# An encoder layer on eight cores: where attention's denominators are added up, and when x's second half is asked for

**Profiler page.** The page is one execution under the profiler, slowest core; times in us unless marked ns, Lnnn a source line. Parts: engine busy times, 40 slices in busy tenths (PEclk is TensorE's granted clock), DMA queues, the critical chain, the costliest instruction groups (busy, mean ns, idle before and its releaser), DMA issues.

```text
span 2923.4 us, 47476 instructions; the slowest of 8 cores (2920.0 to 2923.4 us)
## 1 busy us (share of the span) xinstructions
PE 2884.7 (99%) x14660; PEld 1301.0 (45%) x14660; DVE 1424.6 (49%) x2311; ACT 1173.6 (40%) x1846; POOL 500.8 (17%) x479
## 2 busy tenths in 40 slices
PE   6999999999999999999999999999999999999998
PEld 2444454444444444444445444444444444444443
DVE  3445535453444456554453546555445355545346
ACT  3122366643656552321136664321114667431113
POOL 0012100332132321310010032320010123220001
PEclk9999999999999999999999999999999999999999
DMA  8983531263465536222222112522222221133222
GB/s 186 235 175 103 123 102 60 74 143 108 102 152 123 116 99 219 87 74 82 84 73 73 65 59 73 202 73 80 80 80 73 73 65 58 67 94 124 78 80 94
DMA packets 83326, 300.37 MB, mean 103 GB/s; under 512 B 9744, under 2 KB 9744, under 8 KB 82832
## 3 DMA queue, kind: packets, MB, share of 16 engines
q1 hardware_dynamic: 61216, 218.16, 22.7%
q0 software_dynamic: 21872, 79.18, 13.7%
HBM read 282.62 MB, written 68.68 MB: 120 GB/s over the span
## 4 chain that ended last, share of the span: by engine, by line
PE 90%; ACT 5%; issue 3%; DMA 1%; DVE 1%; POOL 0%; ACTq 0%; SPq 0%; DVEq 0%; POOLq 0%
PE ps L701 42%; PE ps L717 21%; PE ps L833 7%; PE ps L856 4%; PE ps L841 3%; PE ps L872 3%; PE ps L775 2%; PE ps L761 2%; PE ps L795 2%; PE ps L749 2%; ACT sb_hrs L1046 2%; ACT sb_hrs L1043 2%; DMA sb_h<-x 1%; PE ps L877 1%; PE ps L806 1%
## 5 line engine op out<-in xcount | busy, mean ns | idle before, releaser
L701 PE MATMUL ps<-sb_xn,sb_ring 128*128 128x512 bf16 x5632 | 1252.6, 380 | 12.2 <-DVE sb_xn L1126 6.7
L701 PEld LDWEIGHTS ps<-sb_xn,sb_ring 128*128 128x128 bf16 x5632 | 539.8, 98 | 680.4 <-issue 52.8
L717 PE MATMUL ps<-sb_act,sb_ring 128*128 128x512 bf16 x2816 | 626.8, 379 | 0.0
L968 ACT ACTIVATE sb_th<-ps 128x512 f32<-128x512 f32 x224 | 133.7, 597 | 755.5 <-PE ps L701 755.4
L717 PEld LDWEIGHTS ps<-sb_act,sb_ring 128*128 128x128 bf16 x2816 | 269.7, 98 | 328.6 <-issue 10.9
L1195 DVE SCALAR_TENSOR_TENSOR sb_h<-ps,sb_h 128x512 f32<-128x512 f32 x384 | 265.0, 691 | 285.0 <-PE ps L717 284.3
L1151 DVE SCALAR_TENSOR_TENSOR sb_wg<-sb_th,ps 128x512 bf16<-128x512 f32 x224 | 154.1, 688 | 400.4 <-ACT sb_th L968 400.4
L554 POOL TENSOR_TENSOR sb_rstd<-sb_rstd,sb_P 128x512 f32<-128x512 f32 x144 | 188.3, 1318 | 682.8 <-ACT sb_P L927 682.8
L1067 ACT ACTIVATE sb_P<-ps 128x1024 bf16<-128x1024 f32 (+1 forms) x208 | 207.2, 996 | 217.4 <-PE ps L775 213.7
L833 PE MATMUL ps<-sb_xn,sb_ring 128*128 128x512 bf16 x1024 | 231.4, 379 | 0.1
L749 PE MATMUL ps<-sb_xn,sb_ring 128*128 128x512 bf16 x832 | 195.9, 379 | 0.0
(11 more groups left out here) (81 smaller groups left out, 2388.5 us busy)
## 6 DMA issues: line engine op xcount, KB each, us to landing
sb_ring<-wb SPq DMA_DIRECT2D x297, 512.0 KB, 3.3
sb_ring<-w POOLq DMA_DIRECT2D x99, 512.0 KB, 6.2
wb<-sb_ring SPq DMA_DIRECT2D x99, 512.0 KB, 5.1
out<-sb_h POOLq DMA_DIRECT2D x24, 512.0 KB, 3.4
sb_h<-x SPq DMA_DIRECT2D x16, 512.0 KB, 16.1
sb_h<-x POOLq DMA_DIRECT2D x16, 512.0 KB, 6.4
out<-sb_h POOLq DMA_DIRECT2D x16, 256.0 KB, 2.3
sb_ring<-p POOLq DMA_DIRECT2D x4, 512.0 KB, 5.6
```

The lines of the kernel that those rows point to most:

```text
L701: mm = pe.matmul(b, lhsT=r[:, e, k, :], rhs=xn[n % 2][:, k, slab(s)], start=(k == 0), stop=(k == 7))
L717: mm = pe.matmul(b, lhsT=r[:, m % 2, c, :], rhs=act_b[:, 2 * c + s, :], start=(c == 0), stop=(c == nch - 1))
L968: act.activation(out=take_th(i % 2, s_wg, i + 1), in_=ps[2 * (i % 2)], func=AF.Tanh, scale=0.5).then_inc(s_th, 1)
```

**Starting point.**

| | us |
|---|---|
| time, median of 3 runs (lowest, highest) | 2923.83 (2922.78, 2924.12) |
| the profiled execution: its own time | 2924.41 |
| the profiled execution: span of its slowest core | 2923.4 |
| TensorE busy (matmuls) in that span | 2884.7 (99%) |
| VectorE busy | 1424.6 (49%) |
| ScalarE busy | 1173.6 (40%) |
| GpSimd busy | 500.8 (17%) |

**Task.**

```python
h = h + 0.5 * swiglu_ffn(rms_norm(h), w_gu1, w_down1)
u = rms_norm(h)
qa, ka, va, qb, kb, vb = split(u @ w_in)          # q and k are RMS-normed per head
ya = attention_A(qa, ka, va)   # 8 heads, own chunk of 64 and 8 chunks before, relative bias
yb = attention_B(qb, kb, vb)   # 8 q heads, 2 kv heads, own chunk and 2 before, ALiBi, sinks
# one chunk of queries:
scores = q @ k.T * dh ** -0.5 + bias              # masked outside the band
probs  = softmax(scores)       # B: with one sink logit more in the denominator
out    = probs @ v
h = h + (sigmoid(u @ wga) * (ya @ w_A) + sigmoid(u @ wgb) * (yb @ w_B)) @ w_out
h = h + 0.5 * swiglu_ffn(rms_norm(h), w_gu2, w_down2)
h = h + sigmoid(rms_norm(h) @ w_pg) * (p @ w_pe)
```

**Patch.** Three things. At the start, x's second half is asked for right behind the first, without waiting for the first to land; GpSimd asks for two units of weights, not four, before the second half has landed, and does so when the third quarter of x's first half, not the first, is there; TensorE does two, not three, chunks of the first slab before the second slab's, and squares and sums of the second slab's norm come in the first two groups. In attention, GpSimd adds up all fills of every pair, and the ones-product is one per pair and head over that total. The second fill's weighted sums are now a slot later in every pair and the first fill's too; the ones-product and ScalarE's Ln and Exp stand one slot behind the pair's last sums, and VectorE's `outputs` two slots behind them.

```diff
 def gu_order(n, w, T):
-        order[:6] = [(c, s) for s in range(2) for c in range(3)]
+        order[:4] = [(c, s) for s in range(2) for c in range(2)]
...
-ROW_SUMS = ([], [(False, 0, 512, 0)], [(False, 0, 384, 0), (True, 0, 128, 384)],
-            [(False, 384, 512, 384), (True, 128, 512, 0)], [])
+def row_sums_of(gs):
+    if gs > 0:
+        a = [[],
+             [(False, 0, 512, ("P", 0), 0)],
+             [(False, 0, 384, "acc", 0), (False, 0, 128, "acc", 384)],
+             [(False, 128, 512, "acc", 0), (False, 384, 512, "acc", 384)],
+             [(True, 256, 512, "acc", 0), (True, 0, 256, "acc", 256)]]
+        b = [[],
+             [(True, 128, 384, ("P", 128), 0), (True, 384, 512, ("P", 384), 256),
+              (True, 0, 128, ("P", 0), 384)]]
+    else:
+        a = [[],
+             [(True, 0, 128, ("P", 0), None), (False, 128, 512, ("P", 128), 0),
+              (False, 384, 512, "acc", 384)],
+             [(True, 256, 512, "acc", 0), (True, 128, 256, "acc", None)]]
+        b = [[],
+             [(True, 128, 384, ("P", 128), 0), (True, 384, 512, ("P", 384), 256),
+              (True, 0, 128, ("P", 0), None)]]
+    return a, b
...
 def attention_slots(n):
-    sums = [[] for _ in range(len(fs) + 3)]
+    sums = [[] for _ in range(len(fs) + 4)]
     for k, f in enumerate(fs):
-        sums[k + (3 if FILLS[f]["first"] else 2)].append(f)
+        sums[k + max(2, 4 - FILLS[f]["i"])].append(f)
...
 def sp_program(sp):
-        sp.wait_ge(s_x[0][6], 16)
         for k in range(0, 8, 2):
             sp.dma_start(out=h[0][:, k:k + 2, slab(1)], in_=x_d[0, :, k:k + 2, slab(1)]
...
 def pool_program(pool):
-                if final and f >= 5:
-                    pool.wait_ge(s_av, LAST_FILL[x["pair"] - 1] + 1)
+                if final and x["pair"] > 0:
+                    pool.wait_ge(s_dsum, x["pair"])
...
-        pool.wait_ge(s_x[0][0], 16)
-        casts_until(3)
-        pool.wait_ge(s_xs[6], 16)
+        pool.wait_ge(s_x[0][4], 16)
+        casts_until(1)
+        pool.wait_ge(s_xs[4], 16)
         casts_until(NSLOT - 1)
...
 def pe_program(pe):            # in weighted
-                take(D_BANK, s_yln, x["pair"] + 1)
...
-                if x["added"] and not x["last"]:
-                    continue
-                if x["added"] and j == 0:
-                    pe.wait_ge(s_rs, x["rs"])
-                    for e in range(2):
-                        pe.matmul(ps[D_BANK][64 * e:64 * e + 64, :], lhsT=ones_bf[:, 0:64], rhs=sq[e],
-                                  start=True, stop=False, skip_group_check=True)
-                for e in range(2):
-                    mm = pe.matmul(ps[D_BANK][64 * e:64 * e + 64, q0:q1], lhsT=ones_bf[:, 0:64],
-                                   rhs=P[f % NP][:, e, at:at + q1 - q0], start=start, stop=stop,
-                                   skip_group_check=True)
             mm.then_inc(s_av, 1)
+
+        def row_sums(g):
+            pe.wait_ge(s_rs, FILLS[LAST_FILL[g]]["rs"])
+            b = take(D_BANK, s_yln, g + 1)
+            for e in range(2):
+                mm = pe.matmul(b[64 * e:64 * e + 64, :], lhsT=ones_bf[:, 0:64], rhs=sq[e],
+                               start=True, stop=True)
+            mm.then_inc(s_dsum, 1)
...
         def attend(n, beat):   # PE
+                if k > 0:
+                    for f in sums[k - 1]:
+                        if FILLS[f]["last"]:
+                            row_sums(FILLS[f]["pair"])
                 for f in sums[k]:
                     weighted(f)
...
         def attend(n, beat):   # ACT
-                for f in sums[k]:
-                    if FILLS[f]["last"]:
-                        denominators(FILLS[f]["pair"])
+                if k > 0:
+                    for f in sums[k - 1]:
+                        if FILLS[f]["last"]:
+                            denominators(FILLS[f]["pair"])
...
         def denominators(g):
-            act.wait_ge(s_av, LAST_FILL[g] + 1)
+            act.wait_ge(s_dsum, g + 1)
...
         def attend(n, beat):   # DVE
-                if k >= 1:
-                    for f in sums[k - 1]:
+                if k >= 2:
+                    for f in sums[k - 2]:
                         if FILLS[f]["last"]:
                             outputs(FILLS[f]["pair"])
```

More of the change, by code:

```diff
@@ L239, in attention_fills @@
                     em += len(factors) + len(masks)
-                    adds = ROW_SUMS[i] if len(own) == 5 else []
+                    adds = row_sums_of(gs)[0 if pr < 4 else 1][i]
                     rs += len(adds)
-                    fills.append({"n": n, "s": s, "gs": gs, "pr": pr, "parts": parts,
+                    fills.append({"n": n, "s": s, "i": i, "gs": gs, "pr": pr, "parts": parts,
                                   "factors": factors, "masks": masks, "first": i == 0,
                                   "last": i == len(own) - 1, "em": em,
-                                  "added": len(own) == 5, "adds": adds, "rs": rs,
+                                  "adds": adds, "rs": rs,
                                   "width": max(at + q1 - q0 for _, q0, q1, at in parts),
@@ L367, in build_nc @@
     s_av = sem("av")
+    s_dsum = sem("dsum")
     s_m3 = sem("m3")
@@ L564, in row_sums @@
             pool.wait_ge(s_em, x["em"])
-            for i, (final, q0, q1, at) in enumerate(x["adds"]):
+            for i, (final, q0, q1, source, at) in enumerate(x["adds"]):
+                out = (sq_all if final else tt_all)[:, 0:2, q0:q1]
                 old = tt_all[:, :, q0:q1]
-                if FILLS[f - 1]["first"]:
-                    old = P[(f - 1) % NP][:, :, q0:q1]
+                if source != "acc":
+                    old = P[(f - 1) % NP][:, :, source[1]:source[1] + q1 - q0]
                 if x["rs"] - len(x["adds"]) + i > 0:
                     pool.wait_ge(s_rs, x["rs"] - len(x["adds"]) + i)
-                if final and f >= 5:
-                    pool.wait_ge(s_av, LAST_FILL[x["pair"] - 1] + 1)
-                pool.tensor_tensor(out=(sq_all if final else tt_all)[:, 0:2, q0:q1], in0=old,
-                                   in1=p[:, :, at:at + q1 - q0], op=ALU.add).then_inc(s_rs, 1)
+                if final and x["pair"] > 0:
+                    pool.wait_ge(s_dsum, x["pair"])
+                if at is None:
+                    pool.tensor_copy(out=out, in_=old).then_inc(s_rs, 1)
+                else:
+                    pool.tensor_tensor(out=out, in0=old, in1=p[:, :, at:at + q1 - q0],
+                                       op=ALU.add).then_inc(s_rs, 1)
         def attend(n, beat):
@@ L707, in ffn @@
                     if job == (0, 0):
-                        for j in share(2 * g + e - 3, 3, 8):
+                        for j in share(2 * g + e - 1, 3, 8):
                             bare_sum(0, 0, 8 + j)
@@ L986, in ffn @@
                 i = q * 44 + c0 * 2 + g
-                if job == (0, 0) and g < 3:
-                    for j in range(8 + 3 * g, min(11 + 3 * g, 16)):
+                if job == (0, 0) and g < 2:
+                    for j in range(8 + 3 * g, 11 + 5 * g):
                         square(0, 0, j)
@@ L998, in ffn @@
                     half_tanh(i)
-                if job == (0, 0) and g == 2:
+                if job == (0, 0) and g == 1:
                     norm_ln(0, 0, 1)
@@ L1064, in attend @@
                         act.wait_ge(s_av, old + 1)
-                        if FILLS[old]["added"]:
-                            act.wait_ge(s_rs, FILLS[old + 1 if FILLS[old]["first"] else old]["rs"])
+                        act.wait_ge(s_rs, FILLS[old + 1 if FILLS[old]["first"] else old]["rs"])
                     act.activation(out=P[f % NP][:, :, 0:x["width"]], in_=pair[2][:, :, 0:x["width"]],
                                    func=AF.Exp).then_inc(s_exp, 1)
-                for f in sums[k]:
-                    if FILLS[f]["last"]:
-                        denominators(FILLS[f]["pair"])
+                if k > 0:
+                    for f in sums[k - 1]:
+                        if FILLS[f]["last"]:
+                            denominators(FILLS[f]["pair"])
         def denominators(g):
             pr = g % 8
-            act.wait_ge(s_av, LAST_FILL[g] + 1)
+            act.wait_ge(s_dsum, g + 1)
             if g % 16 < 2:
```

**Predicted.** The prediction took TensorE, busy 99% of the span, as the bound: 2923.8 - 14.5 (shed columns) + 28.5 (new waits) - 7 (start) = about 2930 us, slightly slower; range 2911 to 2938.

**After the run.** The edit cost 0.84% of the run time.

The change made the kernel slower: 2948.41 us against 2923.54 us, a ratio of 1.0084 (95% interval 1.0068 to 1.0099).

The account below looks back on a forecast made before the run.

Parts of the forecast that it names:

- The waits: At O_BANK hand-overs, TensorE waits for VectorE's output: 22 in down stretches, 27 us, six others 1 or 2 us; 28.5 us.
- What TensorE sheds: In the attention windows, ones-products lose 33,792 columns per head (54,272 go, 20,480 come): 14.5 us less.
- The start: Before steady matmuls at 44.47 us: x asked for sooner, less weight traffic, two groups instead of three; 7 us less.
- What the prediction said of GpSimd: In attention, GpSimd, busy for 17%, has room for its adds, which end a slot or more before the product.
- The unlikely side: At O_BANK hand-overs, VectorE is mostly early enough: waits of only some 8 us, time about 2910 us.

**Why the prediction missed, though it had the direction and the cause.**

The prediction said slower, about 2930 us; measured were 2948 us. Its mechanism was right. Attention is spread in slots over the matmul groups of a feed-forward block. The change moves VectorE's output of a pair of heads into the slot in which the next pair's first weighted sums start, and in a down stretch VectorE adds the last matmul group into h before it. So TensorE waits for the single bank of the weighted sums, which that output frees. That wait is the main cause of the loss. The trace after the change shows it 22 times, 31.2 us of idle time in all. With the output alone put ahead of the add, the changed kernel took 2917 us; with the output alone put late in the old kernel, that took 2971 us instead of 2924. What failed is the size of three terms of the sum, all to the same side.

- **The waits (predicted 22 in down stretches at 1.25 us and 1 or 2 us elsewhere, 28.5 us; measured 33 us).** The count was exact: of the 28 hand-overs of this kind all 22 in down stretches waited, and none of the other six. One cost 1.5 us in the mean, counted from start to start. Thirteen cost 1.35 us, where the price had left out most of the 0.14 us that pass between the end of the output and TensorE's first sum (2416.49 to 2416.63). The price was also read off a slot in which TensorE first does 0.33 us of scores; eight of the 22 stand at the end of an attention window, where no scores are left, and these and one more cost 1.7 us. The 33 us come out the other way too: the four stretches with attention fell by 29 us when the output went ahead of the add (868.4 to 839.4 us), and some 4 us were still waited there.
- **What TensorE sheds (predicted 14.5 us; measured 9 us).** This is the largest miss. The columns were right, 14.1 us at the matmul rate. But the prediction priced a ones-product, the matmul with ones that adds up a pair's denominators, as its columns alone. Before, the products stood between weighted sums, which have the same shape, 128 rows by 64 columns; after, every one stands in a slot without sums, between scores (64 by 128) and large matmuls (128 by 128). In the pairs with two fills that is a change of shape more than before; in the others the product takes the place of a slot of sums. In the traces, the four stretches have 607 changes of shape after and 564 before. One adds about 0.10 us to the columns, and one from a product to a large matmul 0.12 us (0.336 us from the start of its last 512 columns, which take 0.213). Summed over both traces, the changes take 60.8 us against 55.2, so 5.6 of the 14.1 us are given back. With the products of 32 pairs put behind their weighted sums the stretches fell from 839.4 to 831.7 us, 3.7 us more than the 4 us of vanished waits explain. The Trainium skill, in "TensorEngine Tiling (Array Packing)", Key Properties, states that a change of the tiling mode drains TensorE. The trace agrees, with 0.09 to 0.12 us for a change.
- **The start (predicted 7 us less; measured 2 to 3 us less).** The prediction took as its mark the point from which large matmuls run steadily. The second half of x came sooner, and its norm with it, and that point moved from 44.47 to 37.66 us, about as forecast. But the prediction took all of that as gain. Sixteen matmuls of work that stood ahead of that point now stand behind it, 3.5 us, and the step left out the other side of the reordering: the first weights are asked for only when three quarters of x's first half are there, they landed at 21.5 us, and the first large matmul went from 17.4 to 21.7 us. With the start alone changed, the old kernel took 2920.7 to 2921.8 us, about 2 us less than before (ratio 0.9993, 0.9980 to 1.0005).

Sum by measured terms: 33 of waits, less 9, less 2.9, and up to 2 us behind the last stretch with attention, make 23 us, where the span grew by 23.5.

No term of the prediction stands for those last 2 us. The traces show where they arise: at one wait for ScalarE (L1138), 1.96 us long after the change and 1.68 before, 0.3 us on every core. Behind it, on three of the eight cores, the granted clock of TensorE fell to the level of 1.2 GHz, and some eight large matmuls stood 0.43 us apart instead of 0.21, which makes 1.7 us more. The same stretch on such a core (first line, the slowest) and on one that kept the clock (second line; the clock is the third figure from the end):

```profile
2640.70:2645.50 4.80, 4.76 (x15) 1.84 (x16) 4.35 (x7) 0.98 (x2) 0.58 (x1) 0.64 0.30 111
2640.70:2645.50 4.80, 4.74 (x22) 2.18 (x23) 4.34 (x7) 1.55 (x3) 0.58 (x1) 1.00 0.29 55
```

Both waited 2.0 us there. Why ScalarE came 0.3 us later, and why only some cores lost clock behind the same wait, stays open.

What the prediction said of GpSimd, that it has room, held: in the changed kernel TensorE waited for none of its sums. (With the products of 32 pairs a slot sooner it waited for one, 0.7 us.) The unlikely side that it named, waits of only some 8 us, is about what the kernel does once the output goes ahead of the add: 4 us of waits and 2917 us. So the changed sums are a gain, of some 6 us with the start; the place of one VectorE instruction cost 33 us, over three times what the fewer columns brought net.

**What to carry to other kernels.**

When work is set back by a slot, follow the buffer that it frees to its next taker, and look at what the engine that frees it must do first within that same slot: here 0.7 us of work that began 0.5 to 0.9 us too late, 22 times, outweighed every matmul saved. A matmul that has a shape of its own is priced with the change into and out of that shape, so put it beside others of the same shape. Where a gain is read as a point of the trace that moves to the left, count the work that was done ahead of that point on either side.

**What the runs showed of the hardware that was not expected.**

VectorE's two-operand bf16 product, by which it puts the bias factors on P, became slower with more adds running on GpSimd (672.7 us busy instead of 500.8). The mean of one of 128x512 was 442 ns before (216 of them, first line) and 592 ns after (second line), with no change of its own; with only the output set late and GpSimd's work as before it was 449 ns.

```profile
L1247 DVE TENSOR_TENSOR sb_P<-sb_P,sb_E 128x512 bf16<-128x512 bf16 x216 | 90.7, 442 | 58.2 <-ACT sb_P L1067 58.1
```

```profile
L1270 DVE TENSOR_TENSOR sb_P<-sb_P,sb_E 128x512 bf16<-128x512 bf16 x216 | 123.4, 592 | 50.4 <-ACT sb_P L1089 50.1
```

The Trainium skill, in "SBUF — State Buffer", SBUF: two separate sides, states that VectorE and GpSimd share one pair of ports: when an instruction of VectorE with two inputs in SBUF meets one of GpSimd that reads SBUF, the one that starts first holds the pair to its end. The trace agrees in direction: single products lasted up to 3,112 ns after, up to 1,486 before. Which instruction held the ports is not shown. VectorE had the room, at half its time busy. That this cost little here is shown by the kernel with the output ahead of the add, where GpSimd's work was the same and TensorE waited 2.9 us for VectorE's output in all.
